# Turning the first quarter of a pair ahead of a group's last weight split, and another order of groups in the second half of the first layer

### Which function is being tuned?

```python
h = rmsnorm(x, attn_norm[layer])
p = h @ even_w_in[e]                                    # 2048 x 6144
qa, ka, va, qb, kb, vb = jnp.split(p, [...], axis=-1)
oa = chunked_relpos_attention(qa, ka, va, a_rel_bias)   # 8 heads of 128   ("A")
ob = diff_attention(qb, kb, vb, t5_b, b_lambda, b_subln, lam_init)   # 4 heads, 2 maps each ("B")
#   in diff_attention:  a = p[:, :, 0] - lam * p[:, :, 1];  o = a @ v
#                       return rmsnorm(o, subln_g) * (1.0 - lam_init)
mix = jnp.concatenate([oa, ob], axis=-1) @ even_w_out[e]
```

### Which lines change?

`turn_pair` of the first four blocks is now hung ahead of the split of unit 7 of the X group itself, the other three quarters ahead of units 0 to 2 of the next group (before: units 0 to 3). The B half runs its groups as X X V X X V in place of X V X X X V. B's pairs run in groups 1, 2, 4, 5 (before 1, 3, 4, 5). The norms of B's pairs 0 and 1, each with the pair's value product `V_` ahead of it, go to group 3, units 0 and 6 (before: groups 2 and 4).

```diff
-    order_of = {"A": "XVXXVX", "B": "XVXXXV"}
+    order_of = {"A": "XVXXVX", "B": "XXVXXV"}
...
-        at_v = {"A": (1, 4), "B": (1, 5)}
+        at_v = {"A": (1, 4), "B": (2, 5)}
...
                 if number(pp, j) < 7:
-                    put(at, g, 4, 5 if number(pp, j) == 6 else 4, lambda: T_(e, pp, j))
-                if number(pp, j) < 6:
+                    put(at, g, 4, 5 if number(pp, j) > 4 else 4, lambda: T_(e, pp, j))
+                if pp == "A":
                     put(at, g, 4, 6, lambda: V_(e, pp, j))
...
-                    put(at, g, 4, 5 if number(pp, j) == 6 else 4, lambda: pt_(e, pp, j))
+                    put(at, g, 4, 5 if number(pp, j) > 4 else 4, lambda: pt_(e, pp, j))
...
                 for n in range(4):
-                    put(at, g, n, 0, lambda n=n: turn_pair(e, pp, j, range(4 * n, 4 * n + 4)), early=True)
+                    at_g, at_u = (g, n - 1) if n else (g - 1, 7)
+                    if at_g >= 0:
+                        put(at, at_g, at_u, 0, lambda n=n: turn_pair(e, pp, j, range(4 * n, 4 * n + 4)), early=True)
...
-        def norm_steps(name, e, at, j, g):
+        def norm_steps(name, e, at, j, g, u, later):
 
             if name == "pe":
-                put(at, g, 4, 0, lambda: b_st(e, j))
+                put(at, g, u, 0, lambda: V_(e, "B", j))
+                put(at, g, u, 2, lambda: b_st(e, j))
             elif name == "act":
-                put(at, g, 2, 0, lambda: b_sq(e, j))
-                put(at, g, 5, 0, lambda: rstd_act(e, "B", j))
-                put(at, g, 7, 0, lambda: b_hi(e, j))
+                put(at, g, u, 0, lambda: b_sq(e, j))
+                put(at, g, u, 3, lambda: rstd_act(e, "B", j))
+                put(at, g, u, 5 + later, lambda: b_hi(e, j))
             else:
-                put(at, g, 5, 0, lambda: b_a(e, j), early=True)
-                put(at, g, 6, 0, lambda: b_on(e, j))
-                put(at, g, 7, 0, lambda: b_lo(e, j))
+                put(at, g, u, 3, lambda: b_a(e, j), early=True)
+                put(at, g, u, 4 + later, lambda: b_on(e, j))
+                put(at, g, u, 5 + later, lambda: b_lo(e, j))
...
+                if name == "dve":
+                    put(at, 5, 7, 0, lambda: turn_pair(e, "A", 3, range(4)), early=True)
                 return at
             pair_steps(name, e, at, "A", 3, 0)
-            norm_steps(name, e, at, 0, 2)
-            norm_steps(name, e, at, 1, 4)
-            for j, g in enumerate((1, 3, 4, 5)):
+            norm_steps(name, e, at, 0, 3, 0, 0)
+            norm_steps(name, e, at, 1, 3, 6, 1)
+            for j, g in enumerate((1, 2, 4, 5)):
                 pair_steps(name, e, at, "B", j, g)
```

### Where does the old version spend its time?

The page is one execution under the profiler, slowest core; times in us unless marked ns, Lnnn a source line. Parts: engine busy times, 40 slices in busy tenths (PEclk is TensorE's granted clock), DMA queues, the critical chain, the costliest instruction groups (busy, mean ns, idle before and its releaser), DMA issues.

```text
span 2482.4 us, 32094 instructions
## 1 busy us (share of the span) xinstructions
PE 2455.6 (99%) x11356; PEld 2039.5 (82%) x11356; DVE 1721.7 (69%) x2624; ACT 1201.2 (48%) x1579; POOL 51.7 (2%) x72
## 2 busy tenths in 40 slices
PE   9999999999999999999999999999999999999997
PEld 7888788888888888888888888888888888888786
DVE  7667777666666666667867666666665666888985
ACT  6444455444444444445554544444444444556773
POOL 1000000000000000000220000000000000100000
PEclk9999999999999999999999999999999999999998
DMA  7555556666666655557545666666665555765453
GB/s 243 175 176 171 163 176 191 194 193 194 194 191 193 191 195 195 195 168 217 169 144 170 195 194 187 196 194 193 194 192 195 192 193 194 223 180 166 146 199 132
DMA packets 284589, 463.15 MB, mean 187 GB/s; under 512 B 18399, under 2 KB 101009, under 8 KB 283978
## 3 DMA queue, kind: packets, MB, share of 16 engines
q1 hardware_dynamic: 282080, 453.64, 59.3%
q0 software_dynamic: 1792, 8.11, 1.0%
q10 hardware_dynamic: 618, 0.09, 0.0%
HBM read 459.63 MB, written 2.14 MB: 186 GB/s over the span
## 4 chain that ended last, share of the span: by engine, by line
PE 82%; DVE 4%; ACT 1%; issue 1%; DVEq 0%; ACTq 0%
PE PG L258 75%; PE PG L234 3%; PE PG L233 1%; DVE ws L210 1%; PE PG L246 0%; ACT ws L204 0%; DVE cacc L1537 0%; PE PG L1315 0%; PE PS L877 0%; PE PS L834 0%; PE PO L891 0%; DVE pT L1208 0%; PE PO L1324 0%; DVE x L2088 0%; ACT ts L1738 0%
## 5 line engine op out<-in xcount | busy, mean ns | idle before, releaser
L210 DVE TENSOR_TENSOR ws<-raw,ws 128x1024 fp32r<-128x1024 f32 x859 | 1053.0, 1227 | 690.1 <-ACT ws L204 683.8
L258 PE MATMUL PG<-ws,hs 128*128 128x512 f32 x6336 | 1454.6, 390 | 0.2 <-DVE hs L580 0.2
L204 ACT ACTIVATE ws<-raw 128x1024 fp32r<-128x1024 f32 x859 | 908.6, 1059 | 1079.9 <-PE PG L258 1005.0
L258 PEld LDWEIGHTS PG<-ws,hs 128*128 128x128 f32 x6336 | 1185.1, 188 | 246.1 <-issue 0.6
L258 PE MATMUL PG<-ws,fs 128*128 128x512 f32 x2112 | 479.0, 389 | 0.0
L258 PEld LDWEIGHTS PG<-ws,fs 128*128 128x128 f32 x2112 | 396.4, 188 | 82.3
L258 PE MATMUL PG<-ws,os 128*128 128x512 f32 x1152 | 264.7, 390 | 0.3 <-DVE ws L210 0.3
L258 PEld LDWEIGHTS PG<-ws,os 128*128 128x128 f32 x1152 | 215.5, 188 | 45.2 <-DVE ws L210 0.7
L597 DVE STREAM_TRANSPOSE turnb<-qst 32x256 f32<-32x256 f32 x352 | 153.4, 436 | 7.2
L234 PE MATMUL PG<-hs,ws 128*128 128x512 f32 x368 | 128.9, 394 | 0.0
L233 PE MATMUL PG<-hs,ws 128*128 128x256 f32 x345 | 98.8, 286 | 0.2 <-DVE hs L580 0.2
(11 more groups left out here) (290 smaller groups left out, 884.2 us busy)
## 6 DMA issues: line engine op xcount, KB each, us to landing
raw<-in_w_gate SPq DMA_DIRECT2D x176, 512.0 KB, 4.2
raw<-in_w_up SPq DMA_DIRECT2D x176, 512.0 KB, 4.4
raw<-in_w_down SPq DMA_DIRECT2D x176, 512.0 KB, 3.6
raw<-in_even_w_in SPq DMA_DIRECT2D x128, 256.0 KB, 3.0
raw<-in_w_in SPq DMA_DIRECT2D x52, 512.0 KB, 3.7
raw<-in_odd_w_in SPq DMA_DIRECT2D x44, 512.0 KB, 3.7
raw<-in_even_w_in SPq DMA_DIRECT2D x32, 512.0 KB, 3.7
raw<-in_even_w_out SPq DMA_DIRECT2D x32, 512.0 KB, 3.8
```

Source lines behind the costliest of these rows:

```text
L204: e.activation(ws[j % RING][:, :, 0, :], raw[:, j % RING], ACT.Copy).then_inc(s_hi, 1)
L210: e.tensor_tensor(w[:, :, 1, :], raw[:, j % RING], w[:, :, 0, :].bitcast(F32), ALU.subtract).then_inc(s_lo, 1)
L258: ins = e.matmul(out[:, b, :], x_, w[:, kk, :, h, :], start=first and kk == 0 and n == 0, stop=last and kk == 1 and n == 2)
```

### How fast was the old version?

| | before |
|---|---|
| time, median of 3 runs | 2483.89 us (2482.7 to 2484.55) |
| time of the profiled execution | 2484.22 us |
| its span | 2482.4 us |
| TensorE matmul busy in the span | 2455.6 us (99%) |
| VectorE busy | 1721.7 us (69%) |
| ScalarE busy | 1201.2 us (48%) |
| four units of projection on TensorE (48 matmuls, at 246.95 us) | 11.16 us |
| ScalarE's half of one weight split (L204), mean | 1.06 us |
| VectorE's half of one weight split (L210), mean | 1.23 us |
| drain of one X group to `natqk` (two instructions, at 281.10 us) | 1.27 us |
| four block transposes (a quarter of a pair, at 287.31 us) | 1.78 us |
| VectorE's steps of one `b_on` (281.42 to 283.81 us) | 2.39 us |

### What was expected?

TensorE bounds the stretch except where it waits for VectorE's last block transpose; 7.1 us of waits plus 1.8 us of clock make 8.9, less half a us: 2483.9 - 8.4 = 2475.5 us, range 2474.0 to 2480.0 us.

### Did it help?

New time over old: 0.9963, so close to no change.

| | before | after |
|---|---|---|
| time, median of 7 runs each | 2483.89 us (2482.7 to 2484.75) | 2474.6 us (2474.18 to 2475.41) |
| time of the profiled execution | 2484.22 us | 2474.6 us |
| its span | 2482.4 us | 2472.8 us |
| TensorE matmul busy in the span | 2455.6 us | 2452.1 us |
| VectorE busy | 1721.7 us | 1722.0 us |

The ratio after to before is 0.9963, 95% interval 0.9951 to 0.9974: 9.3 us less, and clear of noise.

A forecast was written before the change was run, and what follows sets the result against it.

The forecast's parts named there:

- Which waits would go: TensorE's five waits at a pair's scores, 7.1 us, all go: VectorE's row 12.3 us against 13.8, 1.4 us early.
- The last, longest wait (3.28 us): Scores of the last pair: a norm's 2.39 us and its low part's 0.87 us stood ahead of its turning.
- The close pair: Last pair: its turning ends about 0.5 us before its scores are due; half a us taken off the gain.
- The clock: Two 20 us stretches behind the 3.28 us gap, granted clock 0.95 and 0.96: 1.8 us of lost work returns.
- What moved behind it: The delayed last split feeds a unit three units later with some 3 us slack; nothing behind this stretch waits.
- The way to slower: Group 4: norm and softmax work crowd VectorE, splits fall behind, TensorE stands some 13 us, near 2490 us; slower: chance 0.03.

### Why was the prediction right, and one term that it lacked?

The main cause: before the change TensorE stood still five times in the first layer, for 7.1 us in all, because VectorE's last block transpose of a pair ended after the five units of projection that should have hidden it. The changed kernel has no such wait, and its time is 2474.6 us against 2483.89. Of the 9.3 us, the waits are 7.1; the rest is mostly time that TensorE lost behind the waits, about 1.5 us of it at the low clock behind the longest. With the first quarter put ahead alone the kernel took 2477.8 us and kept one wait of 1.86 us; with the new order of groups and norms alone it took 2480.15 us and kept six short waits of 3.8 us together.

- **Which waits would go.** The prediction said all five, by adding VectorE's work from the group's end: 12.3 us with the quarter ahead, against 13.8 us for TensorE's five units, so 1.4 us early (its own terms give 1.5). Right: at A's last pair the last quarter ended 1.16 us ahead of the scores.
- **The last, longest wait (3.28 us) comes from a norm in front of the turning.** Right, and shown: with the old order of groups kept, the first quarter ahead and only `b_on`, `b_hi` and `b_lo` of one pair moved six units on, the kernel took 2474.8 us, beside 2474.67 for the change on the same chip. The order of groups is hardly a cause of its own: between the same two instructions it is worth 0.25 us.
- **The close pair.** The prediction gave the last turning 0.5 us of room and took half a us off the gain for it. It had 0.65 us, TensorE did not wait, and the half us was not spent.
- **The clock.** The prediction expected 1.8 us back, as the sum of 1.0 and 0.8 us out of two coarse stretches. The direction was right; the size is about 1.5 us. The long wait cost 1.76 us beyond itself (25.81 us before and 20.77 us after between the same two instructions, less 3.28), and some 0.3 us of that is the price that the short waits have too, with the clock at 1.00. By single microseconds the clock was at 0.51, 0.50, 0.50 and 0.79 of full speed, 1.70 us short together, of which 0.15 fell on time in which TensorE was idle anyway. A gap of 4.29 us put into the changed kernel at the same place lengthened the stretch by 6.18 us and the kernel to 2481.66 us, so what is lost at the low clock does reach the end.
- **The term that was lacking.** The sum counted a short wait at what its bracket shows. It costs 0.29 us more: 0.17 us because the matmul behind it no longer starts before the one ahead has ended (without the wait it starts 0.16 us before that end), and 0.12 us in the first scores (1.34 us against 1.22). Four short waits make 1.2 us. The page "TensorE: Matmul & The Clock Gate" of the Trainium skill (section "Single matmul latency") puts the drain of a single bf16 matmul, the time that it takes beyond its columns, at about 175 ns. The 0.17 us is of that size; these matmuls are not bf16, and no run here shows that the two are the same thing.
- **What moved behind it.** The prediction said that the split now delayed would have some 3 us of slack and that no wait further on would take the gain back. Right: it ended at 281.74 us, for a unit that began at about 285.0 us (the projection ahead of the last scores ended at 290.49, less two units of 2.75), and TensorE's waits in the rest of the kernel stayed at 0.3 us or less each. The slack depends on where the norm stands, though: with the first quarter ahead alone and the norm left in place, one weight load waited 0.40 us for the split after that one.
- **The way to slower.** The prediction named splits that fall behind in the crowded group until TensorE stands for some 13 us, for which it gave no terms. Nothing of it came: TensorE has no wait for a split in the first 420 us of the changed kernel.

So the forecast of 8.4 us less (2475.5 us) goes over into the 9.3 measured by this sum: 0.5 us too little for the close pair, 1.2 us behind the short waits left out, 0.3 us too much for the clock, and 0.3 us that the changed kernel's profiled execution lost in its start-up (the same matmul at 40.96 us against 40.69), where nothing was changed. That adds up to 9.5 us. The term left out is alone larger than the whole miss of 0.9 us, since the clock and the start-up pulled the other way; that part of the closeness is luck.

### What carries over to other kernels?

When an engine waits for a helper's last step, add up the helper's work from the event that frees it, and look for where it stands idle inside that row: here a step that needed only the drained data stood behind one that also needed another engine's half. Anything without a deadline that is hung in front of such a row, here one norm of 3.3 us, is paid by the bottleneck engine; move it behind the row, but check what its new place delays: the same norm eight units on made a new wait of 0.99 us, and six units on it made none. Count a wait of TensorE at more than its bracket: here 0.3 us more for a short one, and 1.8 us more for one that let the clock fall.

### What did the runs show of the hardware?

The cost of a gap of TensorE has a step in it. In the kernel before (1.63 us) and in the kernels with one part of the change alone (0.85 and 1.86 us), gaps of up to 1.86 us left the granted clock at 1.00. Short gaps cost 0.25 to 0.29 us beyond themselves, the 1.86 us one included once the late split ahead of it is set apart. The gaps of 3.28 us (the kernel before) and 4.29 us (put into the changed kernel) were followed by about 3 us of work at 0.50, which is 1.2 GHz, and cost 1.76 and 1.89 us beyond themselves. No run has a gap between 1.86 and 3.28 us, so where the step lies stays open. It is one reason why the two parts of the change, 6.6 and 4.2 us when each is made alone, don't add up to 9.3: either of them alone keeps the clock whole, and either shortens some of the same waits.
